# First MLP product with its sides exchanged: weights stationary, 256 tokens streamed

**Trace summary.** The page is one execution under the profiler, slowest core; times in us unless marked ns, Lnnn a source line. Parts: engine busy times, 40 slices in busy tenths (PEclk is TensorE's granted clock), DMA queues, the critical chain, the costliest instruction groups (busy, mean ns, idle before and its releaser), DMA issues.

```text
span 2138.0 us, 22686 instructions
## 1 busy us (share of the span) xinstructions
PE 2016.0 (94%) x8850; PEld 1218.5 (57%) x8850; DVE 700.5 (33%) x981; ACT 433.3 (20%) x666; POOL 12.9 (1%) x20
## 2 busy tenths in 40 slices
PE   7999999989999999977899999999999999999987
PEld 4688887687478879765544444434444343444333
DVE  3555532464355550152221222122122312222132
ACT  0444332112134431043101101101010011011003
POOL 0000000000000000000000000000000000000000
PEclk9999999899999999767799999999999999999998
DMA  9444612101353461203379999999998999999962
GB/s 376 159 196 157 235 60 102 55 0 40 157 207 158 195 264 43 79 1 136 139 310 368 421 366 421 396 390 408 376 422 363 422 408 375 409 377 421 385 269 99
DMA packets 67809, 543.36 MB, mean 254 GB/s; under 512 B 7552, under 2 KB 7552, under 8 KB 10528
## 3 DMA queue, kind: packets, MB, share of 16 engines
q1 hardware_dynamic: 65296, 533.53, 61.3%
q0 software_dynamic: 2160, 7.87, 1.0%
q10 hardware_dynamic: 288, 1.05, 0.1%
HBM read 541.37 MB, written 1.05 MB: 254 GB/s over the span
## 4 chain that ended last, share of the span: by engine, by line
PE 92%; DVE 4%; ACT 2%; issue 1%; DMA 0%; DVEq 0%; SPq 0%; ACTq 0%
PE ps L1963 16%; PE ps L1949 10%; PE ps L1978 8%; PE ps L504 7%; PE ps L614 6%; PE ps L616 5%; PE ps L615 5%; PE ps L1992 5%; PE ps L937 3%; PE ps L1143 3%; PE ps L2054 2%; PE ps L1342 2%; PE ps L2041 1%; PE ps L945 1%; PE ps L2023 1%; PE ps L1347 1%
## 5 line engine op out<-in xcount | busy, mean ns | idle before, releaser
L1963 PE MATMUL ps<-ring,arena 128*64 128x512 f32 x1536 | 334.9, 594 | 0.0
L1963 PEld LDWEIGHTS ps<-ring,arena 128*64 128x64 f32 x1536 | 108.2, 137 | 214.3 <-issue 214.3
L2186 DVE TENSOR_SCALAR arena<-ps 128x512 f32<-128x512 f32 x40 | 27.7, 692 | 600.0 <-PE ps L1963 344.5
L1949 PE MATMUL ps<-ring,arena 128*128 128x512 f32 x512 | 224.0, 596 | 0.0
L614 PE MATMUL ps<-ring_split,arena_split 128*128 128x512 f32 x512 | 206.7, 404 | 7.5 <-DVE ring_split L770 7.5
L616 PE MATMUL ps<-ring_split,arena_split 128*128 128x512 f32 x512 | 204.3, 399 | 0.0
L615 PE MATMUL ps<-ring_split,arena_split 128*128 128x512 f32 x512 | 204.3, 399 | 0.0
L770 DVE TENSOR_TENSOR ring_split<-ring,ring_split 128x1024 fp32r<-128x1024 f32 x128 | 155.5, 1224 | 121.0 <-ACT ring_split L822 121.0
L1978 PE MATMUL ps<-ring,arena 128*64 128x512 f32 x768 | 170.1, 595 | 0.0
L1949 PEld LDWEIGHTS ps<-ring,arena 128*128 128x128 f32 x512 | 97.8, 191 | 117.2 <-issue 115.9
L822 ACT CAST ring_split<-ring 128x1024 fp32r<-128x1024 f32 x128 | 132.9, 1049 | 111.5 <-PE ps L616 111.5
(11 more groups left out here) (365 smaller groups left out, 2036.0 us busy)
## 6 DMA issues: line engine op xcount, KB each, us to landing
ring<-experts_dram SPq DMA_DIRECT2D x384, 1024.0 KB, 10.6
ring<-weights_dram SPq DMA_DIRECT2D x57, 2048.0 KB, 8.8
row_buf<-rows_dram POOLq DMA_DIRECT2D x15, 512.0 KB, 8.8
ring<-weights_dram SPq DMA_DIRECT2D x3, 1024.0 KB, 11.6
tab<-tables_dram SPq DMA_DIRECT2D x1, 2285.0 KB, 17.8
x<-tokens_dram SPq DMA_DIRECT2D x1, 1024.0 KB, 4.9
arena<-rows_dram SPq DMA_DIRECT2D x2, 512.0 KB, 18.8
xT<-weights_dram SPq DMA_DIRECT2D x1, 1024.0 KB, 6.8
```

The costliest lines, as they stand in the source:

```text
L1949: ins = T.matmul(bank(2 * half_ + m), xs_big[:, 2 * c + d, :], w[:, d, m * STEP:(m + 1) * STEP], start=False, stop=c == 3 and d == 1, skip ...
L1963: ins = T.matmul(bank(first_bank + m)[at:at + SMALL], xs_small[:, 2 * c + d, SMALL * (j - 1):SMALL * j], w[half_][:, d, m * STEP:(m + 1) * ...
```

**Timings so far.**

| what | value |
| --- | --- |
| time, median of 3 runs | 2133.72 us (2132.29 to 2135.19) |
| the profiled execution: time, span | 2139.9 us, 2138.0 us |
| TensorE busy, share of the span | 2016.0 us, 94% |
| VectorE, ScalarE busy | 700.5 us, 433.3 us |
| chain that ended last | TensorE 92%, VectorE 4%, ScalarE 2% |
| the three fp32r matmuls of `split_product` (512 executions each) | 206.7 + 204.3 + 204.3 us |
| mean of VectorE's low part of a chunk, of ScalarE's cast | 1,224 ns, 1,049 ns |
| first MLP stage | about 67 to 263 us of the span |
| second MLP stage | about 592 to 786 us |

**Reference program.**

```python
D_MODEL = 1024; SEQ = 256; DEPTH = 2; D_FF = 4 * D_MODEL

def squared_relu_mlp(x, w1, w2):
    return jnp.square(jax.nn.relu(x @ w1)) @ w2

def first_block(x, p, ...):
    for i in range(DEPTH):
        ...
        x = layer_norm(DEEPNORM_ALPHA * x + mix, ln_gain[i, 0], ln_bias[i, 0])
        ff = squared_relu_mlp(x, mlp_w1[i], mlp_w2[i])
        pe = jax.nn.sigmoid(x @ ple_gate_w[i] + ple_gate_b[i]) * (p[i] @ ple_proj[i])
        x = layer_norm(DEEPNORM_ALPHA * x + ff + pe, ln_gain[i, 1], ln_bias[i, 1])
    return x
```

**Patch.** The first product has its sides exchanged. A block of 128 x 128 of the split weights is now stationary, and all 256 tokens stream, so that four blocks of inner columns come out turned, each 128 x 256, in the pair of PSUM banks that the parity of the step names. The transposes and `turn` are gone, and the order on TensorE is `up(s + 1)`, `down(s)`. VectorE's relu now takes the whole 128 x 1024 at once; ScalarE squares it twice, once into the high part and once in place, and VectorE subtracts the two for the low part, ahead of the low parts of the next weights.

```diff
@@ -622,7 +622,7 @@
 
         x_high, x_low = split_scratch(0, KT, SEQ), split_scratch(2048, KT, SEQ)
         hid_high, hid_low = split_scratch(4096, 2, 4, SEQ), split_scratch(6144, 2, 4, SEQ)
-        relu = view(xT[:].rearrange("p k t -> p (k t)"), (2, TILES, STEP))
+        squared = view(xT[:].rearrange("p k t -> p (k t)"), (2, 4, SEQ))
         MLP_CHUNKS, MLP_BUFFERS, MLP_SPLIT_SLOT = 8 * MLP_STEPS, 4, 4
         mlp_base = {}
 
@@ -668,46 +668,24 @@
                 pe.wait_ge(sem("mlp_low"), base + g + 1)
                 return split_buffer(MLP_SPLIT_SLOT, buffer)
 
-            def up_tile(w, c, t):
-                for k in range(2):
-                    m = split_product(ps[:, 0, t * 512:t * 512 + 512], x_high[:, 2 * c + k, t * P:(t + 1) * P],
-                                      x_low[:, 2 * c + k, t * P:(t + 1) * P], w, k,
-                                      c == 0 and k == 0, c == 3 and k == 1)
-                return m
-
-            def up(s, chunks):
-
-                for c in chunks:
-                    if c == 0:
-                        pe.wait_ge(sem("mlp_relu"), 16 * layer + 2 * s)
-                    w = weights_of(up_chunk(s, c), c)
-                    for t in range(TILES):
-                        m = up_tile(w, c, t)
+            def up(s, par, first=False):
+
+                if first:
+                    pe.wait_ge(sem("ple_logit"), TILES * layer + par + 1)
+                else:
+                    pe.wait_ge(sem("mlp_relu"), 8 * layer + s - 1)
+                for c in range(4):
+                    high, low = weights_of(up_chunk(s, c) if not first or par else c, c)
+                    for k in range(2):
+                        for b in range(4):
+                            at = k * STEP + b * P
+                            out_ = ps[:, par, b * SEQ:(b + 1) * SEQ]
+                            xs = x_high[:, 2 * c + k, :], x_low[:, 2 * c + k, :]
+                            opens, last = c == 0 and k == 0 and b % 2 == 0, c == 3 and k == 1
+                            T.matmul(out_, high[:, at:at + P], xs[0], start=opens, stop=False, skip_group_check=True)
+                            T.matmul(out_, high[:, at:at + P], xs[1], start=False, stop=False, skip_group_check=True)
+                            m = T.matmul(out_, low[:, at:at + P], xs[0], start=False, stop=last, skip_group_check=True)
                     m.then_inc(sem("mlp_product"), 1)
-
-            def first_up():
-
-                pe.wait_ge(sem("ple_logit"), TILES * layer + 1)
-                for t in range(TILES):
-                    for c in range(4):
-                        m = up_tile(weights_of(c, c), c, t)
-                        if t == 1:
-                            m.then_inc(sem("mlp_product"), 1)
-                        elif c == 3:
-                            m.then_inc(sem("mlp_first"), 1)
-
-            def turn(s, par, first=False):
-
-                pe.wait_ge(sem("mlp_square"), 16 * layer + 2 * s + 2)
-                if first:
-                    pe.wait_ge(sem("ple_logit"), TILES * layer + 2)
-                else:
-                    pe.wait_ge(sem("mlp_hid_low"), 8 * layer + s)
-                for t in range(TILES):
-                    for k in range(4):
-                        m = T.transpose(ps[:, 1, k * SEQ + t * P:k * SEQ + (t + 1) * P],
-                                        relu[:, par, t, k * P:(k + 1) * P], ident)
-                m.then_inc(sem("mlp_hid_psum"), 1)
 
             def down_tile(par, w, c, t, first=False, last=False):
                 half_, k0 = c // 2, 2 * (c % 2)
@@ -741,25 +719,17 @@
                             m.then_inc(sem("mlp_last"), 1)
 
             def step(s, par, first=False):
-                up(s + 1, (0,))
-                turn(s, par, first)
-                up(s + 1, (1, 2, 3))
+                up(s + 1, 1 - par, first)
                 down(s, par, first)
 
-            first_up()
+            up(0, 0, first=True)
             step(0, 0, first=True)
             step(1, 1)
             with pe.Fori(1, MLP_STEPS // 2 - 1) as i:
                 step(2 * i, 0)
                 step(2 * i + 1, 1)
-            s = MLP_STEPS - 2
-            up(s + 1, (0,))
-            turn(s, 0)
-            up(s + 1, (1, 2, 3))
-            down(s, 0, chunks=(0, 1))
-            turn(s + 1, 1)
-            down(s, 0, chunks=(2, 3))
-            last_down(s + 1, 1)
+            step(MLP_STEPS - 2, 0)
+            last_down(MLP_STEPS - 1, 1)
             for slot in range(4):
                 taken[slot] += 4
 
@@ -777,30 +747,24 @@
                 v_mlp_low(v, layer, c, raw_up(0, c), c)
 
         def v_mlp(v, layer):
-            def step(s, par, first=False, early=False, last=False):
-                for t in range(TILES):
-                    if first and t == 0:
-                        v.wait_ge(sem("mlp_first"), layer + 1)
-                    elif first or t == 0:
-                        v.wait_ge(sem("mlp_product"), MLP_CHUNKS * layer + (4 if first else 8 * s))
-                        if not early:
-                            v.wait_ge(sem("mlp_hid_psum"), 8 * layer + s - 1)
-                    V.tensor_scalar(relu[:, par, t, :], ps[:, 0, t * 512:t * 512 + 512], 0.0, None, ALU.max)\
-                     .then_inc(sem("mlp_relu"), 1)
+            def step(s, par, first=False, last=False):
+                v.wait_ge(sem("mlp_product"), MLP_CHUNKS * layer + (4 if first else 8 * s))
+                V.tensor_scalar(squared[:, par], view(ps[:, par, :], (4, SEQ)), 0.0, None, ALU.max)\
+                 .then_inc(sem("mlp_relu"), 1)
+                v.wait_ge(sem("mlp_square"), 8 * layer + s + 1)
+                V.tensor_tensor(hid_low[:, par], squared[:, par], hid_high[:, par], ALU.subtract)\
+                 .then_inc(sem("mlp_hid_low"), 1)
                 if not last:
                     for c in range(4):
                         v_mlp_low(v, layer, up_chunk(s + 1, c), raw_up(1 - par, c), c)
-                v.wait_ge(sem("mlp_hid_high"), 8 * layer + s + 1)
-                V.tensor_tensor(hid_low[:, par], view(ps[:, 1, :], (4, SEQ)), hid_high[:, par], ALU.subtract)\
-                 .then_inc(sem("mlp_hid_low"), 1)
                 for c in range(4):
                     v_mlp_low(v, layer, down_chunk(s, c) - (4 if last else 0), raw_down(par, c), c)
 
             v.wait_ge(sem("ple_side"), TILES * (layer + 1))
             V.scalar_tensor_tensor(out=side[:], in0=x[:], scalar=ALPHA, in1=side[:], op0=ALU.mult, op1=ALU.add)\
              .then_inc(sem("mlp_side"), 1)
-            step(0, 0, first=True, early=True)
-            step(1, 1, early=True)
+            step(0, 0, first=True)
+            step(1, 1)
             with v.Fori(1, MLP_STEPS // 2 - 1) as i:
                 step(2 * i, 0)
                 step(2 * i + 1, 1)
@@ -837,18 +801,16 @@
 
             def step(s, par, round_, early=False, last=False):
 
-                for t in range(TILES):
-                    a.wait_ge(sem("mlp_relu"), 16 * layer + 2 * s + t + 1)
-                    A.activation(relu[:, par, t, :], relu[:, par, t, :], ACT.Square).then_inc(sem("mlp_square"), 1)
+                a.wait_ge(sem("mlp_relu"), 8 * layer + s + 1)
+                if not early:
+                    a.wait_ge(sem("mlp_product"), MLP_CHUNKS * layer + 8 * s - 4)
+                A.activation(hid_high[:, par], squared[:, par], ACT.Square)
+                A.activation(squared[:, par], squared[:, par], ACT.Square).then_inc(sem("mlp_square"), 1)
                 if not last:
                     slot = 2 * (1 - par)
                     a.wait_ge(unit_full[slot], 16 * round_ + 16 * (base[slot] + 1 + par))
                     for c in range(4):
                         a_mlp_high(a, layer, up_chunk(s + 1, c), raw_up(1 - par, c), c)
-                a.wait_ge(sem("mlp_hid_psum"), 8 * layer + s + 1)
-                if not early:
-                    a.wait_ge(sem("mlp_product"), MLP_CHUNKS * layer + 8 * s - 4)
-                A.copy(hid_high[:, par], view(ps[:, 1, :], (4, SEQ))).then_inc(sem("mlp_hid_high"), 1)
                 slot = 2 * par + 1
                 a.wait_ge(unit_full[slot], 16 * round_ + 16 * (base[slot] + 1))
                 for c in range(4):
```

**After the run.** About level: a run takes 0.33% less time than it did.

| | median | runs |
| --- | --- | --- |
| before | 2133.08 us (2132.29 to 2135.19) | 7 |
| changed | 2126.36 us (2124.71 to 2129.97) | 7 |
| ratio | 0.9967, 95% interval 0.9956 to 0.9979 | |

The change makes the kernel 6.7 us faster. Run once more, in another comparison, the same code came out at 2123.95 us against 2134.61 us, ratio 0.9949 (0.9931 to 0.9967). The intervals are 4 to 9 us for the first comparison and 7 to 15 us for the second, so both hold a gain of 7 to 9 us.

The account below looks back on a forecast made before the run. The prediction took TensorE to bound the kernel where the change acts. It summed +16 us for the first product, -14 for the transposes and +5 for the longer wait to +7 us, 2141 us, range 2116 to 2190.

Parts of the forecast that it names:

- That TensorE bounds the MLP: In three quarters of each MLP stage TensorE is busy for 50.00 of 50 us; VectorE and ScalarE only feed it.
- The price of a 256-column matmul, 0.127 us: First product: 0.107 us of columns plus a fixed 0.020; 1,536 matmuls take 195 us against 179, +16 us.
- the other side: First product: the 0.020 us goes with the columns or isn't paid; 0.112 to 0.117 us a matmul, kernel 2117 to 2125.
- The worse case: First product: half of the 190 ns weight load shows; pitch 0.155 us, kernel about 2185 us, more if wholly exposed.
- The load of the weights hidden behind 256 columns: First product: the load, recorded at 190 ns, is pipelined as in f32 matmuls of 128 columns, so it adds nothing.
- The transposes, 14 us: The eight transposes of each step leave TensorE: 0.87 us, sixteen times, -14 us.
- The longer wait, +5 us: Second step of each layer: TensorE's wait for split weights grows from 3.73 to about 6.2 us, +2.4 us twice.
- The four terms named for it: Helper work before the second step: whole relu 1.2 us, two squares 2.1, hidden layer's low half 1.2, weight chunk's low half 1.2.

**Why the prediction was wrong in its direction.**

The kernel became 6.7 us faster (2126.36 against 2133.08 us, and 10.7 us faster in a second comparison), where 8 us slower was forecast. The main cause of the gain is that 128 transposes left TensorE, and the product that replaced the old one costs the same. With the transposes put back into the changed kernel it took 2140.72 us, 14.4 us more (and 6 us more than the kernel before beside it), and its two MLPs were 14.5 us longer. Of these 14 us a longer wait at the start of each layer takes back 3 to 4: in the traces the two MLPs are 5.9 and 5.0 us shorter than before the change.

- **That TensorE bounds the MLP**: right. It is busy without a break before and after, the wait at the second step apart.
- **The price of a 256-column matmul, 0.127 us, which made the product 16 us dearer**: this is the step that failed. The 0.020 us by which a 512-column matmul exceeds its 0.213 us of columns were taken as a fixed price of each matmul. The excess halves with the columns: the trace after has 0.35 us for three matmuls of 256, 0.1167 us each, and 1,536 x 0.1167 is the same 179 us that 768 x 0.233 were. The error is 16 us, twice the forecast loss, and it turned the sign. The prediction named this as the way to the other side, with 2117 to 2125 us, but put it behind a guess that no row bore out. The trace before has two lengths side by side only in f32, which takes twice the time of its columns:

```profile
299.69 1.89 PE L937 MATMUL ps<-xT,ring 128*128 128x256 f32 x8
1951.53 2.74 PE L1949 MATMUL ps<-ring,arena 128*128 128x512 f32 x6
```

Less the 0.38 and 0.60 us that one of them takes, these start every 0.216 and 0.429 us, against 0.213 and 0.427 of columns: 2 to 3 ns of excess at both lengths. That is not the 20 ns of fp32r, so the kind of the latter was open, and the two ways should have had equal weight. (The worse case beside them was mis-added: half of a load of 0.190 us on top of 0.107 is 0.202 us, not 0.155.)

- **The load of the weights hidden behind 256 columns**: right, by a hair. When each load had only 128 columns to hide behind, a matmul took 0.112 us, though its columns need 0.053; and in f32, 32 columns took 0.11 us behind a load of 128 columns and about 0.03 behind a load of one. So 0.112 us is the floor that the load sets, and the 0.1167 us of the new form lies 4% above it. So near the floor, the excess of the 256-column form over its 0.107 us of columns may belong to the load as well as to the columns; no run separates the two. The Trainium skill, "TensorE: Matmul & The Clock Gate", section "LDWEIGHTS (loading the stationary operand)", gives the number of columns over 1.2 as the nanoseconds of a load, 107 for 128; the trace is 5% above it at full clock, with 112 ns, and at half clock it has 213 ns. Its section "Back-to-back issue gap" says that the spacing is set by both operations, and gives 131 ns for 512 columns in a sustained stream; here the pitch of that form is 233 ns, and the measurement decides.
- **The transposes, 14 us**: right. Put back they cost 14.5 us in the trace, and 12.8 to 16.8 us by the medians, each against the kernel before in its own comparison.
- **The longer wait, +5 us**: right in kind, too large. The wait grew from 3.73 to 5.83 us in each layer, 2.1 where 2.4 was forecast. (The four terms named for it, 1.2 + 2.1 + 1.2 + 1.2, add up to 5.7 us, not to 6.2; by 5.7 the forecast would have been +2.0.) The sum left out what the half clock gives back. In layer 0 TensorE is back at full clock at 88.3 us before the change and 88.2 us after it, while it restarts at 83.0 and at 85.2 us. So 5.3 us were worked at half clock before and 3.0 after, and of the 2.1 us longer wait 1.2 come back. In layer 1 the half clock ends at 614 us in both, the restarts are at 608.1 and 608.3 us, and next to nothing comes back. This gives -7.0 + 2.1 - 1.2 = -6.1 us and -7.0 + 2.1 = -4.9 us, where -5.9 and -5.0 were measured.
- **What the sum didn't hold**: the clock in the stages that weren't touched. The mixer of the changed kernel took 335.6 us in one profile and 329.2 in another, with 47.8 and 34.1 us at half clock, and the part behind the second MLP of the kernel before took 1347.7 and 1342.4 us. Such differences are as large as the gain. They are large enough to explain why one comparison gives -6.7 and the other -10.7 us, with 10.9 us in the changed code; the timed runs have no stages that would show it. Why the clock falls for longer in one execution than in the next stays open.

**What to carry to other kernels.**

Exchanging the sides of a product, so that the result comes out turned, saves the transposes and costs nothing while the stream behind each 128-column weight load is no shorter than the load: here 256 columns were just enough (0.1167 us against a floor of 0.112), and 128 would have lost 198 us. When a matmul runs slower than its columns say, find out with two lengths of the same form whether the excess goes with the instruction or with the columns before it is multiplied by a new count. Look at the first step of a pipelined loop by itself: work put ahead of the next load's split is free further on and is paid in full there, with a stretch at half clock behind it, and its order is worth changing (the kernel without that wait took 2107.83 us).

**What the runs showed of the hardware.**

- In fp32r with 128x128 weights loaded for each matmul, the pitch at full clock is 0.233 us for 512 columns and 0.1167 for 256, which is 9% over 2.4 columns per ns at both lengths. At half clock it is 0.213 us for 256 columns (three in 0.64 us) and 0.427 for 512 (three in 1.28 us, from 84.44 to 85.72 us in the kernel before), without any excess. What takes the 9% at full clock wasn't tried.
- With 128 columns the pitch is 0.112 us at full clock and 0.213 us at half clock: the load of weights slows with the array's clock, to 256 periods of 1.2 GHz for 128 columns. Behind a load of one column, 32 f32 columns took about 0.03 us at full clock.
- With 128 columns behind each load the kernel was at half clock for 47.8 us in each MLP, from the wait at the second step on, though TensorE didn't wait again in it; with 256 columns behind each load the clock was back after 6.8 us. Without that wait, neither MLP had any half clock in its products. Why the one stretch lasts seven times as long stays open.
